# Leaving out 32 bytes between the weight rings and the residual of a 256-token forward pass

## The edit

The 8 floats of `pad` are no longer allocated. All buffers declared behind it lie 32 bytes lower; no instruction is added, removed or reordered.

```diff
         self.wlo = sb("wlo", self.NL * TILE, F32R)
         self.whi = sb("whi", self.NH * TILE, F32R)
-        sb("pad", 8)
         self.x = sb("x", NC * T)
         self.h = operand(sb("h", 2 * NC * T, F32R)[:, :])
```

## What the kernel has to compute

```python
def swiglu(x, w_gu, w_down):
    g, u = jnp.split(x @ w_gu, 2, axis=-1)
    return (jax.nn.silu(g) * u) @ w_down

for layer in range(DEPTH_2):
    h = x + 0.5 * swiglu(rmsnorm_2(x, g[0]), w_ffn_gu[layer, 0], w_ffn_down[layer, 0])
    ...
    h = h + mix
    h = h + 0.5 * swiglu(rmsnorm_2(h, g[2]), w_ffn_gu[layer, 1], w_ffn_down[layer, 1])
    gate = jax.nn.sigmoid(rmsnorm_2(h, g[3]) @ w_ple_gate[layer])
    x = h + gate * (p[layer] @ w_ple_proj[layer])
```

## The kernel as it stood

| what | before |
|---|---|
| median of 3 runs | 3217.73 us (3215.43 to 3219.63) |
| profiled execution, span | 3214.2 us |
| TensorE matmul busy | 3124.6 us, 97%, 27018 instructions |
| VectorE busy | 2486.0 us, 77% |
| ScalarE busy | 1774.4 us, 55% |
| DMA | 598.97 MB, mean 186 GB/s |
| mean granted TensorE clock | 0.993 |
| longest wait of a TensorE matmul | 13.0 us, once, for ScalarE `h` L860 |

### One profiled run, no edit

The page is one execution under the profiler, slowest core; times in us unless marked ns, Lnnn a source line. Parts: engine busy times, 40 slices in busy tenths (PEclk is TensorE's granted clock), DMA queues, the critical chain, the costliest instruction groups (busy, mean ns, idle before and its releaser), DMA issues.

```text
span 3214.2 us, 64278 instructions
## 1 busy us (share of the span) xinstructions
PE 3124.6 (97%) x27018; PEld 3047.6 (95%) x27018; DVE 2486.0 (77%) x3828; ACT 1774.4 (55%) x2727; POOL 3.0 (0%) x6
## 2 busy tenths in 40 slices
PE   6989999998999999999999999999999999998999
PEld 6889999998999999989999989999979999997999
DVE  8998899999887766896676577667667667679766
ACT  4556655666564545674454556455455455467544
POOL 0000000000000000000000000000000000000000
PEclk8999999999999999999999999999999999999999
DMA  7457578544757455536555535556544555553553
GB/s 292 160 171 252 188 270 310 172 149 157 246 175 232 162 190 189 163 122 201 188 183 189 189 127 190 187 177 197 187 142 161 187 189 184 190 184 107 181 188 127
DMA packets 164352, 598.97 MB, mean 186 GB/s; under 512 B 18240, under 2 KB 18272, under 8 KB 163936
## 3 DMA queue, kind: packets, MB, share of 16 engines
q1 hardware_dynamic: 164064, 594.86, 55.7%
HBM read 593.74 MB, written 1.05 MB: 185 GB/s over the span
## 4 chain that ended last, share of the span: by engine, by line
PE 83%; DVE 12%; ACT 2%; issue 2%; DMA 1%; SPq 0%; DVEq 0%; ACTq 0%
PE ps L503 26%; PE ps L505 26%; PE ps L504 26%; DVE wlo L462 3%; PE ps L516 1%; PE ps L510 1%; PE ps L511 1%; ACT whi L450 1%; DVE fa L1883 1%; PE ps L1457 0%; ACT h L2062 0%; DMA land<-w_ada 0%; DMA land<-w_in 0%; DVE land L669 0%; DVE tmps L702 0%
## 5 line engine op out<-in xcount | busy, mean ns | idle before, releaser
L505 PE MATMUL ps<-h,wlo 128*128 128x256 f32 x5184 | 1449.5, 280 | 0.0
L503 PE MATMUL ps<-h,whi 128*128 128x256 f32 x5136 | 1444.6, 281 | 2.3 <-DVE wlo L462 1.2
L504 PE MATMUL ps<-h,whi 128*128 128x256 f32 x5136 | 1435.9, 280 | 0.3 <-issue 0.3
L462 DVE TENSOR_TENSOR wlo<-land,whi 128x1024 fp32r<-128x1024 f32 (+1 forms) x1026 | 1216.6, 1219 | 199.4 <-ACT whi L450 197.9
L450 ACT ACTIVATE whi<-land 128x1024 fp32r<-128x1024 f32 (+1 forms) x1026 | 1031.7, 1047 | 211.9 <-PE ps L505 182.2
L505 PEld LDWEIGHTS ps<-h,wlo 128*128 128x128 f32 x5184 | 976.4, 188 | 0.0
L503 PEld LDWEIGHTS ps<-h,whi 128*128 128x128 f32 x5136 | 967.6, 188 | 5.3 <-DVE wlo L462 3.1
L504 PEld LDWEIGHTS ps<-h,whi 128*128 128x128 f32 x5136 | 967.6, 188 | 1.2 <-issue 0.5
L505 PE MATMUL ps<-y,wlo 128*128 128x256 f32 x1472 | 411.4, 280 | 0.0
L504 PE MATMUL ps<-y,whi 128*128 128x256 f32 x1472 | 411.4, 280 | 0.0
L503 PE MATMUL ps<-y,whi 128*128 128x256 f32 x1472 | 411.4, 279 | 0.0
(11 more groups left out here) (488 smaller groups left out, 3210.2 us busy)
## 6 DMA issues: line engine op xcount, KB each, us to landing
land<-w_gu SPq DMA_DIRECT2D x352, 512.0 KB, 3.5
land<-w_dn SPq DMA_DIRECT2D x176, 512.0 KB, 3.5
land<-w_in SPq DMA_DIRECT2D x136, 512.0 KB, 3.7
land<-w_ada SPq DMA_DIRECT2D x96, 512.0 KB, 4.5
land<-w_up SPq DMA_DIRECT2D x88, 512.0 KB, 4.0
land<-hg_in SPq DMA_DIRECT2D x64, 512.0 KB, 3.5
land<-w_down SPq DMA_DIRECT2D x44, 512.0 KB, 4.1
land<-ple_gate SPq DMA_DIRECT2D x32, 512.0 KB, 4.2
```

What stands on the lines that cost most here:

```text
L462: dve.tensor_tensor(w.lo, g.slot(n), w.hi.bitcast(F32), ALU.subtract).then_inc(*D_("w_lo", n))
L503: pe.matmul(out, w.hi, x.hi, start=first, stop=False, skip_group_check=skip)
L504: pe.matmul(out, w.hi, x.lo, start=False, stop=False, skip_group_check=skip)
L505: return pe.matmul(out, w.lo, x.hi, start=False, stop=last, skip_group_check=skip)
```

## Forecast, written ahead of the run

TensorE was taken to set the time, with matmuls 83% of the chain. Sum: 2507 us x 1.9 / 116.2 = 41 us on the split product's three lines; 3217.7 + 40 = 3258 us, range 3222 to 3282 us.

## On the chip

Slower: a run takes 1.9% more time than it did.

With the filling left out the kernel takes 3278.76 us, the median of 3 runs (3278.28 to 3281.26), against 3217.73 us before. The ratio is 1.0192, 95% interval 1.0174 to 1.0211: slower by 61 us.

What follows compares the result with a forecast made beforehand.

Steps and rivals of the forecast that it cites:

- Direction: Whole kernel: slower without the 32 bytes, chance 0.78 for over 0.2%; within 0.2% 0.12, faster by over 0.2% 0.10.
- The mis-sized term: Split product's matmuls: about 1.5 ns a matmul in the sample becomes 1.5 to 2.2 ns with all three agreeing, likely 1.9.
- The base of the sample: Tiles with first part in whi, 32 bytes apart: 21 steps in 2.44 us, 116.2 ns each, against 117.6 to 117.9 in fr1.
- The count: Three lines of the split product: 78% of the chain that ended last, about 2507 us of 3214.2, pay the dearer step.
- The range: Whole kernel: 3222 to 3282 us around the predicted 3258 us.
- slack would not hide it: TensorE is what the others wait for, so the 41 us shows; a microsecond or two of the waits may shrink.
- The rival: fr1 weights cost by starting 32 bytes off 64; aligning saves up to 0.5 ns a matmul, about 3207 us; faster: 0.10.
- The supposed mechanism: TensorE fetches next weights while present columns stream; agreeing modulo 512, both reads hit the same memory part more often.

## Afterwards

### Why the prediction was right, and where its sum was short

The main cause: TensorE sets the time almost throughout, and without the 32 bytes between the weights and the activations the distance from one matmul's start to the next grows from 116.84 to 119.93 ns on average. Over 23,500 such steps that is 73 us. Two runs show that the distance between the two is what counts. With 288 bytes between weights and activations the kernel took 3217.15 us, 116.85 ns a step, as with 32. With the 32 bytes ahead of the weights, so that weights and activations lie higher together, it took 3279.23 us, 119.93 ns a step, as without them. With what is given back, the profiled span grows by 65 us and the median by 61 us (3217.73 to 3278.76).

- *Direction: right.* The prediction read a sample of the new state in the old trace: for six tiles whose rounded weights lay on the activations' side of the 32 bytes, steps were 117.6 to 117.9 ns against 116.2 ns elsewhere. A kernel that puts all tiles into that state (the 32 bytes between `wlo`, the remainders of the weights, and `whi`, their rounded parts) took 3237.77 us with mean steps of 117.80 ns, as in the sample. The sample told the truth about the state that it was in.
- *The mis-sized term: the step of the estimate that went from two matmuls of three whose weights agree with the moving columns (same address modulo 512 bytes) to all three, "1.5 to 2.2 ns, at a likely 1.9".* It assumed that each matmul with agreeing weights pays its own share. Measured against the mean of before, two of three cost 1.0 ns a step and all three 3.1 ns: the last agreement costs twice as much as the first two together. Why is open. In full agreement the steps no longer vary (22421 of 23492 are exactly 120 ns, where before they ran mostly from 113 to 120 ns), but the evenness is not what costs: with a filling of 96 bytes the mean is the same and the steps go from 115 to 125 ns.
- *The base of the sample.* The 116.2 ns came from 21 steps, whose 2.44 us is the difference of two starts rounded to 0.01 us, enough to move the step by half a nanosecond. At 1 ns the same 21 steps take 2.450 us, 116.7 ns each, close to the 116.84 ns of the whole trace; the 144 steps of the six tiles have a mean of 117.7 ns. That made the sample look 1.5 ns dearer instead of 0.8 to 1.0, and hid part of the first error.
- *The count.* 78% of the chain, 2507 us, is some 21,600 steps; the trace has 23,500, 9% more. 21,600 x 1.9 gave 41 us, 23,500 x 3.09 gives 73.
- *The range: it held by 3 us, and not by its terms.* With 2.2 ns, the dearest price that the prediction named, its sum gives 47 us and 3265 us. That the upper end stood at 3282 us comes from no term, so that 3278.76 us lies inside is in part luck.
- *That slack would not hide it: right.* The prediction let a microsecond or two of waits come back; about 7 us of the 73 did. Some 500 matmuls with 512 moving columns of weights and stationary activations became faster, 233 to 228 ns a step on average; the long distances of 600 ns and more from one matmul's start to the next fell from 89.5 to 83.1 us.
- *The rival (what costs is that an operand itself starts 32 bytes off a multiple of 64, so that the change, which puts all of them on one grid, ends at 3207 us): wrong.* The change made the steps longer. With all activations at the bytes of before and the weights moved by 32 bytes as well, the kernel took 3279.23 us, as much as with neither moved. The relative place decides, as far as one shift of 32 bytes can show it.
- *The supposed mechanism (the next weights are fetched while the present columns stream, and the two reads fall on the same part of memory more often when they agree modulo 512): right as to the two partners, as far as can be told, and wrong as to the rule.* No trace shows a single read. That the cost is between TensorE's own two streams of reads is inferred: it stays where TensorE is alone, near the end of the program. With VectorE and ScalarE idle, 3 GB/s of DMA and a granted clock of 1.00, the steps there are 120.0 ns without the 32 bytes and 116.7 ns with them, and the addresses in PSUM, which the matmuls write, and the instructions are those of before. But it isn't agreement modulo 512 that costs. A distance of 256 bytes took 3279.32 us, 96 bytes 3281.97, 128 bytes 3256.95, 64 bytes 3234.35, 32 bytes 3217.73 and 288 bytes 3217.15 us. In both pairs measured the time goes by the distance modulo 256 (0 as 256, 32 as 288), and within 256 it does not follow the nearness of the operands.

The Trainium skill, "SBUF — State Buffer", section "Who interferes with whom", lists TensorE's two read ports, for moving columns and for weights, as independent, and names only a port pair of VectorE and GpSimd as contended. Here the measurement differs, and it decides: the step depends on the distance between the two buffers, by up to 3.1 ns of 120 between the distances tried, which independent reads would not explain.

The mean step is 116.84 ns at the best distance tried, where 256 columns at the 2.4 GHz of the granted clock would take 106.7 ns. The Trainium skill, "TensorE: Matmul & The Clock Gate", section "Back-to-back issue gap", gives columns / 2.4 + 2.5 ns for a single matmul, which makes 109.2 ns here, an estimate, and says that it counts too little at few columns where each matmul has its own weight load. The traces agree that it is too little; the 8 to 11 ns above it are not explained further here, but for the part that hangs on the distance. For 512 columns the same section has about 131 ns, and there the traces differ: 228 ns without the 32 bytes and 233 ns with them, in the matmuls that stream weights past stationary activations.

Open is why 32 bytes is good and 96 as bad as 0. The order of the accesses would have to be known, and the trace does not show it. Distances of 160, 192 and 224 bytes were not measured, so it is open too whether it matters which of the two buffers is ahead. No filling was tried that is not a multiple of 32 bytes. And which cycle of a weight load meets which column stays unseen.

### What to carry to other kernels

Where TensorE is the limit and each matmul of some 256 columns has a new weight block, the distance in a partition between the weight buffer and the moving buffer is a free parameter, worth 1.9% here. Measure a few fillings (0, 32, 64 bytes) and read the start-to-start distance of the matmuls, not their 280 ns durations. Don't trust a rule such as "not at the same byte modulo 512", which 96 and 256 bytes refute. When a small sample of the new state lies in the old trace, take its difference against the whole trace's mean or over many steps (rows of the timeline are rounded to 10 ns), and don't scale it from a part to the whole in proportion.

### What the runs showed of the hardware

- The step of a 256-column float32r matmul with a new 128x128 weight block lay between 116.8 and 119.9 ns, by the distance of weights and moving columns in the partition: 119.93, 116.84, 117.59, 119.92 and 118.71 ns at 0, 32, 64, 96 and 128 bytes; 119.93 at 256 and 116.85 at 288.
- At a distance of 0 and of 256 bytes nearly every step is exactly 120 ns; at 32 bytes the steps go round in patterns of 113 to 120 ns; at 96 bytes in one of 115 to 125 ns with the same mean of 120. An even rhythm is no sign of the best rate.
- Shifting both operands together by 32 bytes, from full agreement, changes nothing (3279.23 against 3278.76 us).
- With weights moving (512 columns) and activations stationary, the sign goes the other way: 233.3 ns a step with the 32 bytes and 227.9 ns without, the mean of some 500 steps. At 256 bytes it is 227.7 ns, at 64, 96, 128 and 288 bytes 232.4 to 234.1 ns. So agreement modulo 256 is the best of these distances for one order of the roles and among the worst for the other.
- VectorE and ScalarE took the same busy time at every filling tried (2485.6 to 2487.1 us and 1774.3 to 1776.1 us over the fillings of 32 to 288 bytes).
